# Attention products ahead of the convolution's transposes, and a rearranged convolution and expert choice, in a two-block transformer kernel

### What does this kernel compute?

```python
def short_conv_group(xc, b_gate, c_gate, conv_w, conv_out_g):
    y = b_gate * causal_depthwise_conv(c_gate * xc, conv_w)      # width 3, 512 channels
    ...
    yg = rms_norm(yg, ones)                                      # 8 groups of 64 channels
    return yg.reshape(Bsz, S, D_CONV) * conv_out_g

def hierarchical_moe(h, w_router_group, w_router_expert, w_gate, w_up, w_down):
    p_group = softmax(h @ w_router_group)
    g_idx, g_gate = argmax(p_group), max(p_group)
    logits_sel = (h @ w_router_expert).reshape(T, G, E)[g_idx]
    top_vals, top_idx = lax.top_k(logits_sel, 2)
    exp_w = sum(one_hot(top_idx, E) * softmax(top_vals)[..., None])
    comb = one_hot(g_idx, G) * exp_w * g_gate
    return sum over experts of (silu(h @ w_gate) * (h @ w_up) * comb) @ w_down

def second_block(...):
    hn = rms_norm(h, attn_norm_g)
    xc, b_gate, c_gate, q, k, v = split(hn @ w_in)
    y_conv = short_conv_group(xc, b_gate, c_gate, conv_w, conv_out_g)
    y_attn = diff_attention_group(q, k, v, ...)                  # 4 heads, out normed by head
    h = h + concat(y_conv, y_attn) @ w_out
    hn2 = rms_norm(h, ffn_norm_g)
    return h + hierarchical_moe(hn2, ...)
```

### Which lines change?

Five things are done. The products with v come ahead of the convolution's transposes on TensorE, and the copy of the last projected columns (`copies(5)`, which holds v) comes ahead of the convolution's square on ScalarE. The convolution's first product comes ahead of a weight split, the gain is multiplied in ahead of the norm, and `piece(13)` (a split of the output projection's weights) is moved behind the convolution's low halves. The expert choice works on logits that are not yet scaled by the row's norm, picks among all 32 experts with the other groups pushed down by -1e30, and leaves the scaling to the exponentials on ScalarE; the second tile's normed rows, the differences for the exponentials and the copy of the counts come later. The four comparisons of the choices, and those of the picks, are one operation each; the shares have a semaphore of their own. The gathered rows are copied in two halves, each with its own signal, and the shares of the first batch are turned behind the first expert's gate and up products.

The diff, cut to its core (eight columns of indent left out; allocations, the new semaphore's declaration and the ranks' new place in PSUM bank 2 are left out):

```diff
@@ -1407,29 +1407,28 @@
             ins = pe.transpose(dst[:, i * P:(i + 1) * P], h[:, tt, (4 * j + i) * P:(4 * j + i + 1) * P], ident[:, :])
         ins.then_inc(turned, 1)
 
-    def outs():
-        for c in in_copied:
-            pe.wait_ge(c, done + IN_CHUNKS)
+    def outs(tt):
+        pe.wait_ge(in_copied[tt], done + IN_CHUNKS)
         pe.wait_ge(m["aT_sb"], DA_HEADS)
-        for tt in range(TT):
...
+                ins = pe.matmul(dst[:, col], a[:, 0:P], v0, start=hd == 0, stop=True, skip_group_check=True)
+            else:
+                pe.matmul(dst[:, col], a[:, P:2 * P], v0, start=hd == 0, stop=False, skip_group_check=True)
+                ins = pe.matmul(dst[:, col], a[:, 2 * P:], v1, start=False, stop=True, skip_group_check=True)
+        ins.then_inc(m["out"], 1)
 
     in_quarters(pe, "mix_in", 7, after)
 
     def front(products):
+        outs(0)
+        outs(1)
         pe.wait_ge(h_ready, H_AT["mix"] + 1)
         for tt in range(TT):
             turn_half(tt, 0)
-        outs()
         pe.wait_ge(turn_low, 4 * MIX_TURN + 1)
         products(0, 0)
...
@@ -1531,8 +1530,8 @@
     turned_a(2)
     turned_a(3)
     piece(13)
+    copies(5)
     conv_root_act()
-    copies(5)
     act.wait_ge(used, b + IN_PIECES)
     for tt in range(TT):
         high_half(tt, 0, tt + 1)
...
@@ -1607,9 +1606,13 @@
     def weight(i):
         return conv_w[:, i * D_CONV:(i + 1) * D_CONV].rearrange("p (o n) -> p o n", o=1).to_broadcast([P, TT, D_CONV])
 
+    acc = both(CG, D_CONV)
+
+    def conv_unshifted():
+        dve.wait_ge(m["u"], 1)
+        dve.tensor_tensor(acc, both(XC, D_CONV), weight(2), ALU.mult)
+
     def conv():
-        acc = both(CG, D_CONV)
-        dve.tensor_tensor(acc, both(XC, D_CONV), weight(2), ALU.mult)
         dve.wait_ge(m["shifted"], 7 * 16)
         dve.wait_ge(m["cleared"], 1)
         dve.tensor_tensor(by_tile(shifted[0]), by_tile(shifted[0]), weight(1), ALU.mult)
@@ -1621,16 +1624,18 @@
         dve.tensor_tensor(acc, acc, both(BG, D_CONV), ALU.mult).then_inc(m["conv"], 1)
 
     def conv_norm():
+        hc = h[:, :, 0:D_CONV]
+        dve.wait_ge(m["conv"], 1)
+        g_row = conv_gain.rearrange("p (o n) -> p o n", o=1).to_broadcast([P, TT, D_CONV])
+        dve.tensor_tensor(hc, acc, g_row, ALU.mult)
         dve.wait_ge(m["sq"], 3)
         dve.tensor_reduce(conv_sum, both(XC, D_CONV).rearrange("p a (b n) -> p a b n", n=D_CONV // 8), AX,
                           ALU.add).then_inc(m["sum"], 1)
         dve.wait_ge(m["root"], 3)
         step(dve.reciprocal(conv_sum, conv_root))
-        v = both(CG, D_CONV).rearrange("p a (b n) -> p a b n", n=D_CONV // 8)
+        v = hc.rearrange("p a (b n) -> p a b n", n=D_CONV // 8)
         r = conv_sum.rearrange("p (a b o) -> p a b o", a=TT, o=1).to_broadcast([P, TT, 8, D_CONV // 8])
-        step(dve.tensor_tensor(v, v, r, ALU.mult))
-        g_row = conv_gain.rearrange("p (o n) -> p o n", o=1).to_broadcast([P, TT, D_CONV])
-        dve.tensor_tensor(h[:, :, 0:D_CONV], both(CG, D_CONV), g_row, ALU.mult).then_inc(h_ready, 1)
+        dve.tensor_tensor(v, v, r, ALU.mult).then_inc(h_ready, 1)
 
     def low_half(tt, j, number):
         dve.wait_ge(turn_high, 4 * MIX_TURN + number)
@@ -1663,14 +1668,14 @@
     weights(2)
     weights(3)
     piece(11)
+    conv_unshifted()
     piece(12)
-    dve.wait_ge(m["u"], 1)
     conv()
-    piece(13)
     conv_norm()
     dve.wait_ge(used, b + IN_PIECES)
     for tt in range(TT):
         low_half(tt, 0, tt + 1)
+    piece(13)
     for tt in range(TT):
...
@@ -1776,67 +1781,54 @@
 def route_dve(dve, step):
     dve.wait_ge(e["tables"], 1)
     dve.memset(group_pad, -3e38)
-    for tt in range(TT):
...
     dve.memset(plan_f, 0.0)
     n = GROUPS + EXPERTS
     parts = ROUTE[:, 0:CNT].rearrange("p (a i n) -> p a i n", a=TT, i=2)
-    step(dve.tensor_copy(by_tile(logits_low), parts[:, :, 1, :]))
-    have_rstd(dve, 8)
-    for tt in range(TT):
-        c = slice(tt * n, (tt + 1) * n)
-        ins = dve.tensor_tensor(logits[:, c], parts[:, tt, 0, :], logits_low[:, c], ALU.add)
...
     lg = by_tile(logits)
-
-    step(dve.tensor_copy(by_tile(group_pad)[:, :, 0:GROUPS], lg[:, :, 0:GROUPS]))
+    step(dve.tensor_copy(lg, parts[:, :, 1, :]))
+    step(dve.tensor_tensor(by_tile(group_pad)[:, :, 0:GROUPS], parts[:, :, 0, 0:GROUPS], lg[:, :, 0:GROUPS], ALU.add))
     for tt in range(TT):
         c = slice(8 * tt, 8 * tt + 8)
         step(dve.max(group_top[:, c], group_pad[:, c]))
         ins = dve.max_index(group_at[:, c], group_top[:, c], group_pad[:, c])
     step(ins)
     highest = by_tile(group_top)[:, :, 0:1]
-    dve.tensor_tensor(by_tile(group_exp), lg[:, :, 0:GROUPS], highest.to_broadcast([P, TT, GROUPS]),
-                      ALU.subtract).then_inc(e["gexp_in"], 1)
     step(dve.tensor_copy(group, by_tile(group_at)[:, :, 0]))
-    dve.tensor_scalar(group_off, group, float(PER_GROUP), None, ALU.mult)
+    dve.tensor_tensor(lg[:, :, GROUPS:], parts[:, :, 0, GROUPS:], lg[:, :, GROUPS:], ALU.add)
     for tt in range(TT):
-        ins = dve.tensor_scalar(group_hot[:, GROUPS * tt:GROUPS * (tt + 1)], iota[:, 0:GROUPS], group[:, tt:tt + 1],
-                                None, ALU.is_equal)
+        ins = dve.tensor_scalar(group_other[:, GROUPS * tt:GROUPS * (tt + 1)], iota[:, 0:GROUPS], group[:, tt:tt + 1],
+                                NEG, ALU.not_equal, ALU.mult)
     step(ins)
-
     for tt in range(TT):
-        hot = group_hot[:, GROUPS * tt:GROUPS * (tt + 1)].rearrange("p (g o) -> p g o", o=1)
-        ins = dve.tensor_tensor(group_pick[:, EXPERTS * tt:EXPERTS * (tt + 1)].rearrange("p (g e) -> p g e", g=GROUPS),
+        other = group_other[:, GROUPS * tt:GROUPS * (tt + 1)].rearrange("p (g o) -> p g o", o=1)
+        ins = dve.tensor_tensor(mine[:, EXPERTS * tt:EXPERTS * (tt + 1)].rearrange("p (g e) -> p g e", g=GROUPS),
                                 lg[:, tt, GROUPS:].rearrange("p (g e) -> p g e", g=GROUPS),
-                                hot.to_broadcast([P, GROUPS, PER_GROUP]), ALU.mult)
+                                other.to_broadcast([P, GROUPS, PER_GROUP]), ALU.add)
     step(ins)
-    step(dve.tensor_reduce(by_tile(mine), group_pick.rearrange("p (a g e) -> p a e g", a=TT, g=GROUPS), AX, ALU.add))
     for tt in range(TT):
         c = slice(8 * tt, 8 * tt + 8)
-        step(dve.max(top[:, c], mine[:, c]))
-        ins = dve.max_index(top_at[:, c], top[:, c], mine[:, c])
+        v = mine[:, EXPERTS * tt:EXPERTS * (tt + 1)]
+        step(dve.max(top[:, c], v))
+        ins = dve.max_index(top_at[:, c], top[:, c], v)
     step(ins)
-
     step(dve.tensor_copy(pick.rearrange("p (k a) -> p a k", k=2), by_tile(top_at)[:, :, 0:2]))
-    dve.tensor_tensor(gap, by_tile(top)[:, :, 1], by_tile(top)[:, :, 0], ALU.subtract).then_inc(e["gexp_in"], 1)
-    for k in range(2):
-        ins = dve.tensor_tensor(k_of(pick, k), k_of(pick, k), group_off, ALU.add)
-    step(ins)
-    for k in range(2):
-        for tt in range(TT):
-            q = k * TT + tt
-            ins = dve.tensor_scalar(takes[:, q * EXPERTS:(q + 1) * EXPERTS], iota[:, 0:EXPERTS], pick[:, q:q + 1], None,
-                                    ALU.is_equal)
-    step(ins)
+
+    def of_choices(v, n):
+        return v.rearrange("p (q o) -> p q o", o=1).to_broadcast([P, 2 * TT, n])
+
+    def for_choices(v, n):
+        return v.rearrange("p (o n) -> p o n", o=1).to_broadcast([P, 2 * TT, n])
+    step(dve.tensor_tensor(takes.rearrange("p (q n) -> p q n", n=EXPERTS), for_choices(iota[:, 0:EXPERTS], EXPERTS),
+                           of_choices(pick, EXPERTS), ALU.is_equal))
     half = TT * EXPERTS
     dve.tensor_tensor(takes_any, takes[:, 0:half], takes[:, half:], ALU.add).then_inc(e["picked"], 1)
+    dve.tensor_tensor(by_tile(group_exp), by_tile(group_pad)[:, :, 0:GROUPS],
+                      highest.to_broadcast([P, TT, GROUPS]), ALU.subtract).then_inc(e["gexp_in"], 1)
+    dve.tensor_tensor(gap, by_tile(top)[:, :, 1], by_tile(top)[:, :, 0], ALU.subtract).then_inc(e["gexp_in"], 1)
     dve.tensor_scalar(first_slot, pick, float(SLOTS), None, ALU.mult)
+    normed_x(dve, 8, 1)
     dve.wait_ge(e["gexp"], 2)
     step(dve.tensor_reduce(group_gate, by_tile(group_exp), AX, ALU.add))
     dve.reciprocal(group_gate, group_gate)
@@ -1846,18 +1838,17 @@
     step(dve.tensor_tensor(share[:, TT:], share[:, 0:TT], gap_exp, ALU.mult))
 
     dve.wait_ge(e["ranks"], 1)
-    step(dve.tensor_copy(counts, ROUTE[:, CNT:CNT + 3 * EXPERTS]))
-
     def at_choice(table, to):
         step(dve.tensor_tensor(chosen.rearrange("p (k n) -> p k n", k=2), takes.rearrange("p (k n) -> p k n", k=2),
                                table.rearrange("p (o n) -> p o n", o=1).to_broadcast([P, 2, half]), ALU.mult))
         step(dve.tensor_reduce(to, chosen.rearrange("p (q n) -> p q n", n=EXPERTS), AX, ALU.add))
 
-    at_choice(rank, place_of)
+    at_choice(RANKS[:, EXPERTS:], place_of)
```

(118 more changed lines are left out.)

4 lines of the change are left out of this document (1 added, 3 removed).

### Where does the old version spend its time?

One profiled execution on the slowest core, in us unless ns is written; L12 is line 12 of the kernel. 1 busy time (PEld: TensorE's weight loads), 2 busy tenths in 40 slices (PEclk: granted clock), 3 DMA queues, 4 the chain that ended last, 5 costly groups with the idle time before them and its releaser, 6 DMA issues.

```text
span 1651.0 us, 22368 instructions
## 1 busy us (share of the span) xinstructions
PE 1456.6 (88%) x8716; PEld 1115.4 (68%) x8716; DVE 752.7 (46%) x992; ACT 615.3 (37%) x783; POOL 30.8 (2%) x69
## 2 busy tenths in 40 slices
PE   7999999699999999999999999898686767767666
PEld 5888887578888888887788888777554424424433
DVE  4545547845545645456554545676620221211111
ACT  5343545444434543456654434663210111011010
POOL 3000000000000000000010000000000000000000
PEclk9999989899999999999999999999799888989888
DMA  7646644125555546454356565455799999999997
GB/s 214 215 166 202 205 153 155 49 89 191 197 184 197 181 157 215 166 178 153 128 153 209 177 204 179 153 180 199 292 412 417 416 418 419 417 417 418 419 417 295
DMA packets 170768, 396.61 MB, mean 240 GB/s; under 512 B 9507, under 2 KB 107891, under 8 KB 154336
## 3 DMA queue, kind: packets, MB, share of 16 engines
q1 hardware_dynamic: 169152, 392.20, 64.4%
q0 software_dynamic: 1440, 3.72, 1.0%
q10 hardware_dynamic: 128, 0.03, 0.0%
HBM read 393.83 MB, written 1.05 MB: 239 GB/s over the span
## 4 chain that ended last, share of the span: by engine, by line
PE 70%; DMA 11%; SPq 8%; DVE 6%; ACT 3%; issue 2%; DVEq 0%; ACTq 0%
PE psum L250 19%; PE psum L252 19%; PE psum L251 19%; DMA pair_ring<-in_w_exp_up 9%; SPq L1993 8%; PE psum L2045 4%; PE psum L2066 2%; PE psum L2085 2%; DMA pair_ring<-in_w_exp_down 1%; PE psum L532 1%; DVE low L245 1%; ACT hT L405 1%; ACT high L241 1%; DVE hT L415 1%; PE psum L1169 1%
## 5 line engine op out<-in xcount | busy, mean ns | idle before, releaser
L245 DVE TENSOR_TENSOR low<-raw,high 128x2048 fp32r<-128x2048 f32 x179 | 406.5, 2290 | 137.4 <-ACT high L241 134.4
L250 PE MATMUL psum<-high,hT 128*128 128x512 f32 x1088 | 436.2, 401 | 14.1 <-DVE low L2317 5.0
L252 PE MATMUL psum<-high,hT 128*128 128x512 f32 x1088 | 427.5, 393 | 0.0
L251 PE MATMUL psum<-low,hT 128*128 128x512 f32 x1088 | 427.0, 392 | 0.0
L241 ACT ACTIVATE high<-raw 128x2048 fp32r<-128x2048 f32 x179 | 338.4, 1912 | 59.9 <-PE psum L252 53.4
L250 PEld LDWEIGHTS psum<-high,hT 128*128 128x128 f32 x1088 | 206.4, 190 | 59.8 <-issue 8.9
L252 PEld LDWEIGHTS psum<-high,hT 128*128 128x128 f32 x1088 | 206.0, 189 | 44.5
L251 PEld LDWEIGHTS psum<-low,hT 128*128 128x128 f32 x1088 | 206.5, 190 | 40.5
L2066 PE MATMUL psum<-pair_ring,scratch 128*32 128x256 f32 x1984 | 140.4, 434 | 56.7 <-DMA pair_ring<-in_w_exp_up 55.6
L2066 PEld LDWEIGHTS psum<-pair_ring,scratch 128*32 128x32 f32 x1984 | 66.2, 122 | 128.4 <-DMA pair_ring<-in_w_exp_up 76.7
L642 ACT ACTIVATE aT_high<-psum 128x512 fp32r<-128x512 f32 x40 | 23.9, 598 | 321.5 <-PE psum L532 321.5
(11 more groups left out here) (322 smaller groups left out, 1170.9 us busy)
## 6 DMA issues: line engine op xcount, KB each, us to landing
pair_ring<-in_w_exp_down SPq DMA_DIRECT2D x64, 1024.0 KB, 22.3
pair_ring<-in_w_exp_gate SPq DMA_DIRECT2D x62, 1024.0 KB, 22.2
pair_ring<-in_w_exp_up SPq DMA_DIRECT2D x62, 1024.0 KB, 22.8
raw<-in_ffn_w_gate SPq DMA_DIRECT2D x88, 512.0 KB, 4.6
raw<-in_ffn_w_up SPq DMA_DIRECT2D x88, 512.0 KB, 5.6
raw<-in_ffn_w_down SPq DMA_DIRECT2D x88, 512.0 KB, 4.2
raw<-in_gla_w_in SPq DMA_DIRECT2D x24, 512.0 KB, 4.5
raw<-in_sb_w_in SPq DMA_DIRECT2D x24, 512.0 KB, 4.9
```

What stands on the lines that cost most here:

```text
L245: dve.tensor_tensor(low[:, p % RING, :], raw_of(p), high[:, p % RING, :].bitcast(F32), ALU.subtract).then_inc(split, 1)
L250: pe.matmul(psum_out, lhs_high, rhs_high, start=start, stop=False, skip_group_check=True)
L251: pe.matmul(psum_out, lhs_high, rhs_low, start=False, stop=False, skip_group_check=True)
L252: return pe.matmul(psum_out, lhs_low, rhs_high, start=False, stop=stop, skip_group_check=True)
```

### How long did it take before?

| what | value |
|---|---|
| time, median of 3 runs | 1651.76 us |
| time of the profiled execution | 1652.77 us |
| its span in the trace | 1651.0 us |
| TensorE busy | 1456.6 us, 88% of the span |
| VectorE busy | 752.7 us, 46% |
| ScalarE busy | 615.3 us, 37% |
| chain that ended last, shares of the span | PE 70%, DMA 11%, SPq 8%, DVE 6%, ACT 3%, issue 2% |
| moved over the span | 396.61 MB, mean 240 GB/s; 412 to 419 GB/s in slices 30 to 39 of 40 |

### Faster or slower?

Run time stayed within half a per cent, down by 0.43%.

The changed kernel takes 1643.93 us, the median of 11 runs (1642.9 to 1648.47), against 1651.83 us for the kernel before (11 runs). The ratio is 0.9957, with a 95% interval of 0.9948 to 0.9967: 0.43% faster, 5.5 to 8.6 us. The profiled execution took 1647.49 us, its span is 1645.7 us.

The account below looks back on a forecast made before the run. The chain from the mixer to the first expert's products was taken to hold back the weight stream, idle about 11 us. Gains of 4.6, 4.2 and 1.0 us sum to 9.8, less 1: 8.8 us, so 1643.0 us, range 1638.0 to 1648.5.

Parts of the forecast that it names:

- The convolution's norm: In the mixer: first convolution product fills an idle wait, the split leaves the chain, the square waits for v's copies; 1.9 us.
- Products of attention weights and v ahead of the transposes: In the mixer, ahead of the output projection: products with v leave the chain; 2.7 us, net of exposed hT copies.
- The mixer's part: Mixer: 1.9 us for the norm and 2.7 us for the products with v, 4.6 us together.
- The choice of the experts and the picks: Expert choice: later normed_x 1.0 us, fewer small operations 1.7, ranks' copy 0.3, one comparison with later shares 1.2; 4.2 us.
- The copy of the gathered rows in two halves: Between gather and first expert's products: the 1.02 us copy overlaps the gather; 1.0 us gained.
- The 1 us taken off for new waits of VectorE: VectorE's split now stands ahead of the attention norm; new waits cost 1 us of the 9.8 us sum.
- The rival: Split, later copies and longer VectorE work delay attention halves, picks and first expert load by 2 us: 1657 us; slower 0.03.

### Why was the prediction right in its result, and what failed in it?

The forecast was 1643.0 us, 8.8 us less than before, in a range of 1638.0 to 1648.5 us. Measured were 1643.93 us, 0.43% less. In the traces, from a fixed point in the mixer to TensorE's last matmuls, it is 8.08 us less. The forecast's mechanism was right; three of its terms were wrong and one gain was not in it, and that the number came so near is in part luck.

**The main cause.** The kernel gained because the chain of work up to TensorE's first releases of expert weights became 9.4 us shorter (from a split of weights in the mixer to the end of the first expert's gate and up products), and this closed most of a stretch in which the DMA engines had nothing to do: 11.6 us before, 3.6 us after. Behind it the stream runs at some 418 GB/s nearly to the end, so its end follows its restart. With the expert choice's part alone, which leaves the first load where it was, the kernel took 0.9974 of the time before; with the first load held back by 2.8 us in the changed kernel, it took 0.9949, no more than the changed kernel's 0.9957. So the stream's start is not what counts; its restart is. The prediction said so: what shortens the chain moves the whole remaining stream until the gap is used up.

**The convolution's norm, forecast 1.9 us: measured 1.97.** The prediction let the square wait for the copies of the v columns; it began at 1124.91 us, right behind them.

**Products of attention weights and v ahead of the transposes, forecast 2.7 us net: measured 2.82, but 1.62 of it were given back.** This is the first step that failed. The sum took the projection's matmuls to run as fast as before. In the changed kernel TensorE idles for 2.06 us ahead of the transposes and for 1.10 us ahead of the output projection; the granted clock falls to 0.50 at about 1131.5 us, and eight matmuls come 0.43 us apart instead of 0.23. Before, the low clock had come earlier, from about 1126.8 to 1133.6 us, and ended under the transposes and the products with v. With throwaway transposes in the two gaps the clock stayed at 1.00 and the stretch took 1.61 us less. The mixer's part came to 3.2 us instead of 4.6; alone it shortened the path by 3.30 us.

**The choice of the experts and the picks (the one-hot rows made from it), forecast 4.2 us: measured 3.31.** The second step that failed is the one that let the second tile's normed rows (one VectorE operation) just fill VectorE's wait for the ranks, TensorE's counts. It overlooked ScalarE's load of the exponential's table (1.28 us). Before, that load ran right behind the root, 5 us ahead of its use. Now ScalarE first waits for the norm and then for its operands, the load comes after these waits, and VectorE waits 0.93 us for the exponentials. With one throwaway exponential ahead of the waits, the gather began 0.89 us sooner. The Trainium skill, in "ScalarE: Activation LUTs", section "What ACT_TABLE_LOAD costs", gives about 1283 ns for such a load; the trace agrees, with 1.28 us.

**The copy of the gathered rows in two halves, forecast 1.0 us: measured 1.20, and 1.69 us more that were not forecast.** Without the wait for the copy, TensorE goes from the gather straight into the first expert's products, its clock stays at 1.00, and 64 matmuls take 3.66 us instead of 5.35. With the one copy put back, 5.35 us were back as well, and the trace's path was 2.72 us longer.

**The 1 us taken off for new waits of VectorE: 1.28 us were lost, but not there.** This is the third step that failed, and its size came true by luck. The prediction put the loss at a weight split of VectorE that now stands ahead of the attention norm. That split held up nothing:

```profile
1137.59 1.13 DVE L1688 SCALAR_TENSOR_TENSOR h<-psum,levels 128x128 f32<-128x128 f32 x4
...
1141.29 1.04 PE L1407 MATMUL psum<-ident,h 128*128 128x128 f32 x8
```

The last attention rows were ready at 1138.7 us, and TensorE came to transpose them at 1141.3. What was lost came behind the restart. The turning of the shares (TensorE's transposes of each token's weights for its experts), now behind the first expert's gate and up products, puts off its down products: they follow after 2.58 us instead of 1.43. It is the same 2.58 us where the one copy was put back and the gate and up products were slow again, so their speed is not the reason. With this, the release by the third expert's products comes 21.85 us after the first release instead of 20.71. The four pairs freed until then do not last so long, and the stream runs dry again for about 1 us. With the mixer's part of the change alone, which leaves the shares' turning where it was, it does not run dry again, and from restart to end it takes 451.03 us against 450.99 before; with the choice's part alone it takes 452.23. That the turning is what does it within the choice's part is read from the rows: no run put it back alone.

So two errors of 1.6 and 1.7 us, both of TensorE's clock and of opposite sign, cancelled; with only the first of them the forecast would have missed by 2.6 us. The rival said that the new order puts off the first load, and with it the stream. Neither half came true: the first load came 27.26 us after the fixed point in the mixer instead of 28.53, and holding it back by 2.8 us cost nothing. Nor does the rival's 1657 us follow from its 2 us of delay, which would give 1653.8.

### What carries over to other kernels?

Ahead of a stage that streams at the memory's rate, look for the stretch in which the stream stands still, and count what moves its restart; a gain before it counts in full until that stretch is used up. Then measure from that restart to the next releases as well: work that is moved behind the first of them can open a second wait, as it did here with 1.14 us. When work is reordered around a short idle time of TensorE, read the granted clock in windows of 1 or 2 us: closing one wait of 1.1 us was worth 2.7 us of the path, and moving 3.3 us of work out of a chain was worth 1.2 us, as the matmuls behind it became slower. And when an engine gets a new wait, look at whether a table load that used to hide now stands behind it.

### What did the runs show of the hardware?

TensorE's granted clock fell in the changed kernel although no single idle gap near the fall was longer than 2.06 us: the engine had idled for 2.06 and 1.10 us, with 1.09 us of transposes between them, and the clock was 0.50 from about 1131.5 to 1135 us. It has only two levels in these traces, 0.50 and 1.00 (a window with a value between them holds a change), as the Trainium skill says in "TensorE: Matmul & The Clock Gate", section "What's actually happening".

Keeping the engine busy in the two gaps removed that fall, but the next one, among the router's products, came sooner: at 1160.9 us, where the changed kernel still ran at 1.00 until 1162.2 us. Of the 1.61 us won, 0.56 were left at the restart. An idle gap is therefore not worth a fixed price.

The gather's 32 matmuls, each with a weight load of 128x128 from strided rows, take 7.9 us at either level: 7.87 us mostly at 0.50 and 7.92 us at 1.00.
